# Gate spread in runs of four matmul groups behind every second expert unit

### Which function is being tuned?

```python
def peer_ffn(x, w_q, sub_keys, expert_u, expert_v):
    ...
    e = (jnp.take_along_axis(i1, ci // P_TOPK, axis=-1) * N_KEYS
         + jnp.take_along_axis(i2, ci % P_TOPK, axis=-1))
    g = jax.nn.softmax(vals, axis=-1)
    ...
        a = jnp.einsum('cd,ckd->ck', xc, expert_u[ec])
        w = (gc * jax.nn.gelu(a.astype(jnp.float32))).astype(x.dtype)
        return jnp.einsum('ck,ckd->cd', w, expert_v[ec])
```

### What does the change do?

On TensorE and on ScalarE the two groups (or copies) behind each unit are moved: nothing stands behind the even units of a loop pass, and four stand behind the odd ones, which is one block of one-hots. Nothing else is changed: the same matmuls, copies, banks and waits.

```diff
             with pe.Fori(0, SLABS // 2) as i:
                 for k in range(8):
                     u_unit(i * 2 + (U_PLAIN // 4 + k // 4), k % 4)
-                    spread(i, 2 * k)
-                    spread(i, 2 * k + 1)
+                    if k % 2:
+                        for n in range(2 * k - 2, 2 * k + 2):
+                            spread(i, n)
...
             with eng.Fori(0, SLABS // 2) as i:
                 for k in range(8):
                     gelu_unit(i * 2 + (U_PLAIN // 4 + k // 4), k % 4)
-                    evacuate(i, 2 * k)
-                    evacuate(i, 2 * k + 1)
+                    if k % 2:
+                        for n in range(2 * k - 2, 2 * k + 2):
+                            evacuate(i, n)
```

### What did one profiled run look like?

One profiled execution on the slowest core, in us unless ns is written; L12 is line 12 of the kernel. 1 busy time (PEld: TensorE's weight loads), 2 busy tenths in 40 slices (PEclk: granted clock), 3 DMA queues, 4 the chain that ended last, 5 costly groups with the idle time before them and its releaser, 6 DMA issues.

```text
span 2424.9 us, 35086 instructions
## 1 busy us (share of the span) xinstructions
PE 2382.4 (98%) x12248; PEld 2030.8 (84%) x12248; DVE 1724.2 (71%) x2873; ACT 836.3 (34%) x1445; POOL 1150.3 (47%) x747
## 2 busy tenths in 40 slices
PE   8999999999999999899999999999999999999999
PEld 6888888888888887666889999999999888888887
DVE  8888785462433556776628699799887788788777
ACT  4132222100113324776224333444443333333333
POOL 6777776666665550203563788721122333333321
PEclk9999999999999999899999999999999999999999
DMA  4333323333332223000224899999999999999995
GB/s 149 99 108 105 104 95 128 131 108 117 133 108 92 87 80 122 27 1 10 70 87 136 294 309 304 309 347 345 347 338 408 369 342 352 343 347 350 344 345 199
DMA packets 181333, 490.41 MB, mean 202 GB/s; under 512 B 14848, under 2 KB 80512, under 8 KB 181248
## 3 DMA queue, kind: packets, MB, share of 16 engines
q1 hardware_dynamic: 144384, 355.12, 43.8%
q0 software_dynamic: 36864, 134.23, 14.6%
HBM read 436.86 MB, written 52.43 MB: 202 GB/s over the span
## 4 chain that ended last, share of the span: by engine, by line
PE 89%; issue 3%; POOL 3%; DVE 2%; ACT 1%; DMA 1%; SPq 0%; POOLq 0%; ACTq 0%; DVEq 0%
PE ps L689 39%; PE ps L1295 22%; PE ps L1255 17%; POOL spl L2658 2%; PE ps L1276 2%; PE ps L1134 2%; PE ps L1108 1%; POOL rare L2668 1%; PE ps L873 1%; PE ps L1047 1%; PE ps L993 1%; PE ps L1093 0%; DVE st L2218 0%; PE ps L794 0%; PE ps L893 0%
## 5 line engine op out<-in xcount | busy, mean ns | idle before, releaser
L1255 PE MATMUL ps<-hh,spl 128*128 128x384 f32 x2048 | 535.5, 337 | 2.8 <-POOL spl L2658 2.8
L689 PE MATMUL ps<-hh,spl 128*128 128x512 f32 x1728 | 535.2, 389 | 1.5 <-DVE x L1934 0.8
L1295 PE MATMUL ps<-spl,wsp 128*128 128x512 f32 x2304 | 533.2, 391 | 0.1
L1295 PEld LDWEIGHTS ps<-spl,wsp 128*128 128x128 f32 x2304 | 428.1, 188 | 102.7 <-DVE wsp L2484 13.3
L1647 ACT ACTIVATE spl<-ring 128x1024 fp32r<-128x1024 f32 x256 | 271.6, 1061 | 691.3 <-PE ps L1255 344.8
L2531 POOL TENSOR_TENSOR spl<-ring,spl 128x1024 fp32r<-128x1024 f32 (+1 forms) x164 | 428.4, 2612 | 13.1
L689 PEld LDWEIGHTS ps<-hh,spl 128*128 128x128 f32 x1728 | 324.4, 188 | 69.5 <-DVE x L1934 1.2
L1255 PEld LDWEIGHTS ps<-hh,spl 128*128 128x128 f32 x2048 | 370.9, 188 | 6.1 <-issue 5.3
L2529 POOL CAST spl<-ring 128x1024 fp32r<-128x1024 f32 (+1 forms) x164 | 185.1, 1129 | 355.6 <-PE ps L689 336.1
L1255 PE MATMUL ps<-hl,spl 128*128 128x384 f32 x1024 | 342.5, 334 | 0.0
L2429 DVE TENSOR_TENSOR spl<-ring,spl 128x1024 fp32r<-128x1024 f32 x192 | 234.7, 1222 | 148.5 <-ACT spl L1647 148.2
(11 more groups left out here) (451 smaller groups left out, 3403.3 us busy)
## 6 DMA issues: line engine op xcount, KB each, us to landing
ring<-stream_in SPq DMA_DIRECT2D x134, 512.0 KB, 3.5
ring<-u_in SPq DMA_DIRECT2D x128, 512.0 KB, 5.3
ring<-v_in SPq DMA_DIRECT2D x128, 512.0 KB, 6.2
ring<-stream_in SPq DMA_DIRECT2D x60, 704.0 KB, 4.1
gelu<-gst SPq DMA_DIRECT2D x128, 192.0 KB, 5.7
dense<-stage SPq DMA_DIRECT2D x12, 2048.0 KB, 13.1
gl<-gelu SPq DMA_DIRECT2D x32, 768.0 KB, 6.8
gw<-dense SPq DMA_DIRECT2D x32, 768.0 KB, 9.3
```

The lines of the kernel that those rows point to most:

```text
L689: m = pe.matmul(ps[:, bank, :], w[:, part, k0 + k * n:k0 + k * n + P], rhs(k), start=first and k == 0 and part == 0 and rhs is high, stop= ...
L1255: m = pe.matmul(ps[:, bank, 0:TD], w[:, part, k0 + k * P:k0 + (k + 1) * P], rhs(k), start=first and k == 0 and part == 0 and rhs is high, ...
L1295: m = pe.matmul(ps[:, bank, :], wsp[:, j % 2, part, tok], spl[:, j % 2, row, cols], start=False, stop=last and n == 2)
```

### How fast was the old version?

| what | value |
|---|---|
| time, median of 3 runs | 2427.22 us (2425.97 to 2429.71) |
| time of the profiled execution | 2426.9 us |
| its span | 2424.9 us |
| TensorE busy (matmul) | 2382.4 us, 98% |
| VectorE busy | 1724.2 us, 71% |
| ScalarE busy | 836.3 us, 34% |
| GpSimd busy | 1150.3 us, 47% |
| TensorE's mean granted clock | 0.997 of full |
| spread, first to last matmul | 1573.3 to 1817.0 us |

### Did it help?

The kernel now needs 1.4% more time.

The kernel takes 2460.51 us (median of 4 runs, 2459.88 to 2461.53) against 2426.59 us before: slower by 33.9 us, ratio 1.0138 with a 95% interval of 1.0125 to 1.0150. The profiled execution has a span of 2459.6 us at a granted clock of 0.997, as before.

The account below looks back on a forecast made before the run. It took TensorE to bound the spread stage (busy 243.70 of 244 us); 24 runs at 1.3 to 1.45 us each add 31 to 35 us, saving inside, giving 2460 us, range 2452 to 2467; slower 0.95.

Parts of the forecast that it names:

- the third matmul group of a run: TensorE's spread stage: it writes the bank the run's first copy must empty, so TensorE idles 1.2 us from 1698.50.
- 3.25 us from a unit's end to the end of a run of four: TensorE's spread stage: a run of four takes about 3.25 us where two runs of two took 1.9 to 2.0.
- 1.3 to 1.45 us in each of 24 runs: TensorE's spread stage: added time per run of four, 31 to 35 us in all with the saving already inside.
- the rival in the prediction: Spread stage: row gathers or transfers set the end and absorb waits, near 2424 us; faster 0.02, within 0.2% 0.03.
- the first copy, which ended as forecast: ScalarE after split and GELU: copies start at 1699.08, the first ends near 1699.65, with the unit's end at 1697.56.
- the signal and the first weights: TensorE after the first copy of a run: some 0.2 us more before the third group.
- 0.45 for the third group: TensorE after the wait for the first copy: the third group takes about 0.45 us.
- a second hold of the fourth group by the second copy: TensorE at a run's end: the fourth group, held by the copy ending at 1700.16, ends near 1700.8.
- no new wait arising elsewhere: ScalarE, VectorE and the transfers get more time per unit, so no new wait should arise there.
- The saving: TensorE, before the spread's first weight loads: 24 fewer idle gaps of 0.16 us save at most 4 us.

### Why was the prediction right?

- **Main cause.** The kernel became 33.9 us slower because, in runs of four with two PSUM banks, TensorE waits once in each run for a copy on ScalarE. The prediction had the third matmul group of a run wait for the copy that empties its bank, and that copy stand behind a split and a GELU on ScalarE. So it is: TensorE, which hardly waited in this stage before (0.3 us in 244), now waits 29.1 us there, in 24 waits of 1.22 us, each ended by the first copy of the run. With four banks in place of two, the same runs of four took 2426.57 us in all, against 2426.42 for the kernel before beside it: without that wait there is no slowdown. With two banks and the first two copies ahead of the split, the wait was 0.23 us and the kernel took 2437.62 us.

- **The size.** It forecast 3.25 us from a unit's end to the end of a run of four, where two runs of two took 1.9 to 2.0; the trace has 3.26 us. With four banks a run of four took 1.86 us; the 1.40 us more are the 1.22 of idle time and 0.18 by which sixteen matmuls take longer after a wait (1.12 us) than behind a unit (0.94). It forecast 31 to 35 us in all, by 1.3 to 1.45 us in each of 24 runs, and 2460 us; measured are 1.38 us in each (11.70 against 10.32 us for a pair of units), 33.9 us in all and 2460.51 us. The terms could be added because TensorE alone set the pace: nothing gave the waits back later, as the rival in the prediction had it, in which the gathers or the transfers set the end. The stage ended 34.4 us later (last spread matmul at 1851.4 after 1817.0), and the program 33.9.

- **A slip in its sum.** 3.25 less 1.9 to 2.0 us is 1.25 to 1.35 us, or 30 to 32 us in 24 runs, and not the 1.3 to 1.45 and 31 to 35 that it went on with. Two runs of two took 1.88 us before (0.94 twice), and 3.25 less 1.88 is 1.37, close to the 1.38 measured. So the slip brought the forecast nearer to the measured time, which is luck.

- **A step that missed inside the size.** After the first copy, which ended as forecast (2.10 us after the unit's end: 1698.26 and 1696.16), 0.2 us were put down, from no row, for the signal and the first weights, 0.45 for the third group, and then a second hold of the fourth group by the second copy. The third group began 0.05 us after the copy, and the second copy was through (1698.73) in time for the fourth, which was not held by more than some 0.02 us. Instead the two groups took 1.12 us in one piece, more than twice 0.45. The 0.94 us for sixteen matmuls behind a unit leave out what lies before the unit's end: in the trace before they start at 1697.40 and take 1.10, and the unit ends at 1697.56. A group that starts after a wait has no unit's end to hide this in. That the errors cancel to 0.01 us in the length of a run is luck.

- **A step that missed beside it.** The prediction saw no new wait arising elsewhere. One did, once: in the first pass TensorE waits 1.4 us for the low part of unit 65, which VectorE makes behind the first block of one-hots. In the old order the two groups behind unit 64 stood in this place, and 0.3 us of waiting was left to be seen. It is 1.1 us of the 33.9.

- **The saving.** At most 4 us were put down for 24 fewer changes from the unit's matmuls to the spread's. The gaps before the spread's weight loads did fall from 8.0 to 3.8 us, but with the wait taken away (runs of four with four banks) a pair of units was only 0.08 us shorter than before, 1.9 us in 24: not all of a gap in the weight loads is a gap in the matmuls, which run beside them.

The Trainium skill, on the page Perfetto Trace Analysis (Optimizing Tensor Performance, Matmuls), says that independent matmul groups should go round through different PSUM banks, so that the copy of one overlaps the matmuls of the next. These traces agree: the 24 runs of four waited 29.1 us for copies with two banks, and not at all with four. The same page of the Trainium skill (Optimization Strategy) takes a gap that repeats on the engine that should be full as a possible sign of too little SBUF or PSUM for the next tile, and the 24 equal gaps of 1.22 us were that.

### What carries over to other kernels?

A run of producers may be as long as there are buffers free when it starts; the next one waits for the consumer's first release, at the place where that release stands in the consumer's own order. Here that was the third group of four, with two banks free. So read from the trace not how long the copy takes but when it starts after the event that both engines wait for: here 0.6 us of copy came 1.5 us after the unit's end (1697.66 after 1696.16), and moving one 1.06 us instruction behind the first two copies gave back 23 of the 34 us. What merging itself could save here was the gap in the matmuls, 0.08 us for a pair of units, and not the gap in the weight loads.

### What did the runs show of the hardware beside this?

With ScalarE's copies alone in fours, in the single run there is of it, TensorE stood idle for 2.15 us in each of 24 places, and behind fourteen of them its granted clock fell from full (2.4 GHz) to half (1.2 GHz): 0.50 in the row of 1716 to 1718 us, and the unit behind took 5.33 us in place of 4.22. Behind the other ten, of the same length, it stayed full. In the changed kernel the 24 waits of 1.22 us left it at 1.00 throughout. The half clock made that kernel 22 us slower than its waits alone explain.

The Trainium skill's page TensorE: Matmul & The Clock Gate (A second HAM failure mode: psum-queue depth-cycling) tells of a kernel that cycles through PSUM banks and idles a little between matmul groups, so that the clock swings between its two levels. The run with 2.15 us waits agrees with that, by its row at 0.50; the changed kernel, with as many waits of 1.22 us, shows no swing.
